# Loading small parameter vectors as rows and transposing them on TensorE, in an encoder layer on eight cores

## The chip, the cores and the metric

The kernel runs on the eight cores of one Trainium2 chip. Each core takes one sequence of the batch, and no core exchanges data with another. Every core has its own copy of all parameters in its inputs. The metric is device time in microseconds of the slowest core.

## The reference

One residual layer with three sub-layers, each between two RMS norms. Cut to what matters:

```python
h = rms_norm(x, norm_mix_pre)
q, k, v, u, gates = split(h @ w_in)                      # 512, 512, 512, 512, 2048 columns
gate_attn, gate_ssm = split(sigmoid(gates + b_gate))
o_attn = stick_breaking_attention(q, k, v)               # 8 heads x 64, causal
o_ssm  = s5_branch(u, a_re, a_im, log_dt, b, c, d_skip, w_glu, b_glu)
x += rms_norm((gate_attn * (o_attn @ w_ba) + gate_ssm * (o_ssm @ w_bs)) @ w_out, norm_mix_post)
x += rms_norm(memory_cross_attention(rms_norm(x, norm_xa_pre), rms_norm(mem, norm_mem)), norm_xa_post)
up = causal_conv3(rms_norm(x, norm_ffn_pre) @ w_up, conv_w) + conv_b
x += rms_norm((gelu(gate) * val) @ w_down, norm_ffn_post) # gate, val = split(up)
```

The sequence has 4096 rows of 1024 in float32. The small parameters that this change is about are four norm gains (1024 each), `b_gate` (2048), `b_glu` (512), `conv_w` (3 x 5632), `conv_b` (5632), `d` (512), and `a_re`, `a_im` (32 x 64 each). `s5_branch` first makes its matrices out of `a`, `log_dt`, `b` and `c`:

```python
lam_bar = exp((a_re + i a_im) * exp(log_dt))
b_bar = ((lam_bar - 1) / lam) * (b_re + i b_im)
```

## The kernel before

**Order.** Every instruction goes through a small framework (class `FW`): it keeps one list for each of PE, ACT, DVE, POOL and the queue SP in program order, and puts waits on semaphores ahead of an instruction for the buffers that it reads and writes. `FW.barrier` makes the engines wait for each other's last instruction, with `with_sp` also the queue SP; DMAs in flight are not waited for by it. All instructions are replayed in this order, so in the profile all have line 235.

**Start of the program.** Constants are made on POOL and DVE until about 5.5 us. Then POOL issues 27 DMAs (lines 508 to 516) that read the float32 weights from HBM and write them as bf16 to scratch in HBM: the casts. Each waits for the one two places before it, so two are in flight. Their order is `w_in` (4 pieces of 512 columns), `w_glu`, `w_ba`, `w_bs`, `w_in` (4 pieces), `w_out`, `wk`, `wv`, `wq`, `wo`, `up` (8 pieces) and `down` (3 pieces). `w_in` is cut by columns, in runs of 512 elements; `up` in runs of up to 768; the others are contiguous.

**Setup of the state-space part** (`ssm_setup`, called at line 518). SP loads `a_re`, `a_im`, `log_dt`, `b_re`, `b_im`, `c_re`, `c_im` (lines 1254 to 1278). ACT and DVE make sines and cosines from the first three; when `b` and `c` are there, DVE makes matrices from them, then PE and ACT the last ones (`Gm`, `BcRe`, `BcIm`). The setup uses the room of `kT`, `vtok` and the arena, and ends with a barrier.

**Small vectors** (lines 519 to 529). Only behind the setup does SP load the gains, biases, the convolution's weights and `d`, with an element a partition: `g.rearrange("o (k p) -> p (o k)", p=128)`. The four gain loads write one buffer, `gcols`, so that each waits for the one before; the same holds for the four of `dvec`.

**The tiles.** Eight tiles of 512 rows follow. For tile 0, SP loads `x` in four parts into `xres`; later tiles find theirs loaded at the end of the one before. Weights come from the bf16 scratch through a ring of three buffers of 1 MB (`ring_load`), in the order of use: a load waits for its cast and for the products that read the buffer before. Tile 0 starts with norm and transposes into `hT`, then the products with the four first `w_in` pieces (q, k, v as token rows, u). A barrier follows, and the attention stage, in which the steps of the state-space part are woven in on PE, DVE and ACT. In this stage POOL clears the two running sums R by `memset` (lines 952 and 953, at the first key block of each pair of heads), and DVE writes into R after the first block (line 964). POOL has nothing else to do in the tile up to there, but takes its instructions in order like the others: these memsets stand behind its 27 cast issues. Then come gates and branch projections, `w_out`, the cross-attention (with keys and values of the memory in tile 0) and the MLP.

Of the kernel before, what the change touches and what calls it, by code (L numbers as in the profile page):

```python
# [239 lines left out]
def build(ntiles=NTILES, dbg=None):  # L240
# [17 lines left out]
    g_ffn_pre = din("norm_ffn_pre", [1, D]); g_ffn_post = din("norm_ffn_post", [1, D])  # L258
# [11 lines left out]
    with contextlib.ExitStack() as st:  # L270
# [209 lines left out]
        with nc.allow_non_contiguous_dma(reason="small param layouts"):  # L480
# [28 lines left out]
            for (pname, parts) in pieces:  # L509
# [5 lines left out]
                ev_ = fw.dma("pool", lambda e, sv=sv, dv=dv: e.dma_start(out=dv, in_=sv), writes=[B("wbf_" + pname)], dsem=fw.new_dsem())  # L515
                cast_evs.append(ev_)

            ssm_setup(nc, fw, B, sb, ps, PSB, arena, locals())
            for i, g in enumerate([g_mix_pre, g_xa_pre, g_ffn_pre, g_mem]):
                fw.dma("sp", lambda e, i=i, g=g: e.dma_start(out=gcols[:, i, :], in_=g.rearrange("o (k p) -> p (o k)", p=128)),  # L520
                       writes=[B("gcols")], dsem=ds_misc)
            fw.dma("sp", lambda e: e.dma_start(out=bgate[:], in_=b_gate_d.rearrange("o (k p) -> p (o k)", p=128)), writes=[B("bgate")], dsem=ds_misc)
            fw.dma("sp", lambda e: e.dma_start(out=bglu[:], in_=b_glu_d.rearrange("o (k p) -> p (o k)", p=128)), writes=[B("bglu")], dsem=ds_misc)
            fw.dma("sp", lambda e: e.dma_start(out=convw[:], in_=cw_d.rearrange("t (c p) -> p t c", p=128)), writes=[B("convw")], dsem=ds_misc)
            fw.dma("sp", lambda e: e.dma_start(out=convb[:], in_=cb_d.rearrange("o (c p) -> p (o c)", p=128)), writes=[B("convb")], dsem=ds_misc)
            for i in range(4):
                fw.dma("sp", lambda e, i=i: e.dma_start(out=dvec[32 * i:32 * i + 32, :], in_=d_d.rearrange("o (q c) -> c (o q)", c=32)),
                       writes=[B("dvec")], dsem=ds_misc)
            fw.op("dve", lambda e: e.tensor_scalar(out=nbglu[:], in0=bglu[:], scalar1=-1.0, scalar2=None, op0=ALU.mult), reads=[B("bglu")], writes=[B("nbglu")])


        def rms_to_hT(ph, src, srcbuf, ntb, gi, dst, dstbuf):
            xn = sb(ph, "xn", [128, ntb, D], BF16)
# [690 lines left out]
def ssm_setup(nc, fw, B, sb, ps, PSB, arena, L):  # L1224
# [21 lines left out]
    with arena.scope() as ph:  # L1246
# [4 lines left out]
        lamR = sb(ph, "s_lamR", [128, 5, 16], F32); lamI = sb(ph, "s_lamI", [128, 5, 16], F32)  # L1251
        muR = sb(ph, "s_muR", [128, 4, 16], F32); muI = sb(ph, "s_muI", [128, 4, 16], F32)
        fR = sb(ph, "s_fR", [128, 16], F32); fI = sb(ph, "s_fI", [128, 16], F32)
        fw.dma("sp", lambda e: e.dma_start(out=are[:], in_=a_re_d.rearrange("(q g) p -> (g p) q", g=2)), writes=[B("s_are")], dsem=ds)
        fw.dma("sp", lambda e: e.dma_start(out=aim[:], in_=a_im_d.rearrange("(q g) p -> (g p) q", g=2)), writes=[B("s_aim")], dsem=ds)
        ldv = ldt_d.rearrange("o (q g) -> o g q", g=2)
        for g in range(2):
            fw.dma("sp", lambda e, g=g: e.dma_start(out=dt[64 * g:64 * g + 64, :], in_=ldv[0:1, g, :].to_broadcast([64, 16])), writes=[B("s_dt%d" % g)], dsem=ds)
# [171 lines left out]
```

How the kernel before makes its waits and increments, by code:

```python
    def replay(self, e, eng):  # L229
        for item in self.ops[e]:
            if item[0] == "wait":
                eng.wait_ge(item[1], item[2])
            else:
                name, a, k = item[1]
                inst = getattr(eng, name)(*a, **k)
                if item[2] is not None:
                    inst.then_inc(item[2], item[3])
```

## Time and profile before

| | us |
|---|---|
| median of 3 runs | 5825.43 |
| lowest, highest | 5819.23, 5968.6 |
| profiled execution | 5814.62 |
| its span on the slowest core (6) | 5812.5 |
| spans of the eight cores | 5791.4 to 5812.5 |
| busy in the span: PE, DVE, ACT, POOL | 3672.7, 2844.1, 2860.7, 332.5 |

The profile is of one execution. A span is from the first to the last instruction of a core, so it is a little shorter than the device time. Engines are PE (TensorE products), PEld (its weight loads), DVE (VectorE), ACT (ScalarE), POOL (GpSimd); SPq is the queue in which SP issues DMAs. A row with a time in it starts with the start in us from the span's start, then the length; for an SPq row the length is that of the issue, not of the transfer. In brackets stands how long the engine was idle before, and what ended that. The arena is one buffer that all temporary tiles share, so most of them read `arena`; during the setup `kT` and `vtok` are temporary room too.

### The profile page before, as it was taken

How to read it: one execution, taken by the hardware profiler on the slowest of the kernel's cores; microseconds unless marked ns; L12 is line 12 of the kernel's file. 1: busy time of each engine (PE TensorE's matmuls, PEld its weight loads, DVE VectorE, ACT ScalarE, POOL GpSimd, SP SyncE). 2: the span in 40 equal slices, each digit the busy share in tenths (PEclk: the TensorE clock that was granted, in tenths of full speed). 3: DMA queues.
4: the chain of work that ended last, by engine and by line, in shares of the span. 5: the costliest groups of instructions: out<-in, count | busy, mean ns of one | idle time of the engine just before them, and what ended most of it. 6: DMA issues, size and time to landing. Idle time of an engine off the chain costs nothing.

```text
span 5812.5 us, 76858 instructions; the slowest of 8 cores (5791.4 to 5812.5 us)
## 1 busy us (share of the span) xinstructions
PE 3672.7 (63%) x21424; PEld 1592.2 (27%) x21424; DVE 2844.1 (49%) x5083; ACT 2860.7 (49%) x4389; POOL 332.5 (6%) x812
## 2 busy tenths in 40 slices
PE   0004558556866677676766766777766667666667
PEld 0002233222332333223332232322332223322233
DVE  2305446563656373725565255653637436374246
ACT  0002235243535362564546544794639945389635
POOL 0000002000200020000100001000100001000002
PEclk9756778778887888798888988998889998899979
DMA  7991034102420232002410124002330013300023
GB/s 77 105 90 62 29 100 125 62 8 80 117 77 8 80 98 95 8 22 84 134 34 8 48 79 127 21 8 73 98 102 1 8 62 98 113 1 8 22 73 116
DMA packets 444247, 372.62 MB, mean 64 GB/s; under 512 B 50816, under 2 KB 431744, under 8 KB 443264
## 3 DMA queue, kind: packets, MB, share of 16 engines
q1 hardware_dynamic: 426448, 328.91, 18.8%
q0 software_dynamic: 17392, 38.80, 5.9%
q8 instruction: 193, 3.16, 0.2%
q14 instruction: 214, 1.75, 0.1%
HBM read 389.70 MB, written 55.57 MB: 77 GB/s over the span
## 4 chain that ended last, share of the span: by engine, by line
PE 34%; DVE 20%; ACT 19%; issue 14%; DMA 6%; SPq 2%; another core or an unknown queue 2%; POOL 2%; DVEq 1%; ACTq 1%; POOLq 0%
PE pp L235 34%; ACT arena L235 18%; DVE arena L235 17%; SPq L235 2%; POOL arena L235 2%; DMA xres<-x 1%; DVE xres L235 1%; DMA ring<-w_in_bf 1%; DMA out<-xres 1%; DMA ring<-w_out_bf 1%; DVEq L232 1%; DVE hT L235 1%; DMA ring<-w_ba_bf 1%; ACTq L232 1%
## 5 line engine op out<-in xcount | busy, mean ns | idle before, releaser
L235 ACT ACTIVATE arena<-pp 128x1024 bf16<-128x1024 f32 (+5 forms) x1866 | 1466.5, 806 | 1408.9 <-PE pp L235 1221.7
L235 PE MATMUL pp<-hT,ring 128*128 128x512 bf16 (+1 forms) x8960 | 1255.9, 349 | 146.1 <-DMA ring<-w_in_bf 90.5
L235 DVE TENSOR_TENSOR arena<-arena 128x1024 bf16<-128x1024 bf16 (+8 forms) x1400 | 793.2, 578 | 660.8 <-PE pp L235 455.4
L235 ACT ACTIVATE arena<-arena 128x1024 bf16<-128x1024 bf16 (+6 forms) x838 | 714.3, 853 | 290.5 <-DVE arena L235 175.2
L235 PEld LDWEIGHTS pp<-hT,ring 128*128 128x128 bf16 (+1 forms) x8960 | 603.4, 107 | 784.4 <-issue 273.1
L235 PE MATMUL pp<-ring,arena 128*128 128x512 bf16 x2464 | 603.1, 410 | 208.4 <-DVE arena L235 159.8
L235 PE MATMUL pp<-arena,kT 64*128 64x512 bf16 (+3 forms) x2304 | 451.9, 396 | 421.0 <-ACT arena L235 420.2
L235 DVE SCALAR_TENSOR_TENSOR arena<-arena,convw 128x512 f32<-128x512 f32 x704 | 528.4, 751 | 117.8 <-ACT arena L235 65.3
L235 PE MATMUL pp<-ident_bf,arena 128*128 128x128 bf16 x1040 | 118.3, 284 | 725.4 <-DVE arena L235 443.8
L235 PE MATMUL pp<-arena,ntri 128*128 128x512 bf16 (+3 forms) x1152 | 451.2, 397 | 0.0
L235 PE MATMUL pp<-arena,nones 128*128 128x512 bf16 (+2 forms) x1088 | 435.1, 401 | 1.0 <-DVE arena L235 0.7
L235 PEld LDWEIGHTS pp<-ring,arena 128*128 128x128 bf16 x2464 | 254.7, 104 | 549.8 <-issue 305.7
L235 DVE CAST arena<-pp 128x512 bf16<-128x512 f32 (+1 forms) x168 | 150.0, 893 | 348.2 <-PE pp L235 333.5
L235 PEld LDWEIGHTS pp<-arena,kT 64*128 64x128 bf16 x2304 | 124.2, 94 | 690.5 <-issue 676.2
L235 PEld LDWEIGHTS pp<-ident_bf,arena 128*128 128x128 bf16 x1040 | 90.7, 127 | 762.6 <-issue 759.4
L235 ACT ACTIVATE arena<-pp,convb,convw 128x512 f32<-128x512 f32 x352 | 273.8, 778 | 33.5 <-ACT arena L235 0.7
L235 POOL COPY arena<-halo 128x2 f32<-128x2 f32 x352 | 169.8, 482 | 1994.0 <-DVE hT L235 1847.3
L235 DVE RECIPROCAL arena<-arena 128x256 f32<-128x256 f32 (+2 forms) x162 | 230.6, 1423 | 102.0 <-ACT arena L235 88.1
L235 ACT ACTIVATE arena<-xres 128x1024 bf16<-128x1024 f32 x96 | 100.6, 1048 | 337.6 <-DMA xres<-x 323.5
L235 DVE TENSOR_TENSOR ssum<-ss 128x1 f32<-128x1 f32 x96 | 15.3, 159 | 503.8 <-ACT arena L235 503.8
L235 ACT ACTIVATE arena<-pp,bgate 128x512 f32<-128x512 f32 x128 | 87.2, 687 | 320.3 <-PE pp L235 320.2
L235 PE MATMUL pp<-arena,vtok 128*64 128x512 bf16 (+3 forms) x1152 | 236.8, 408 | 8.3 <-ACT arena L235 8.3
(132 smaller groups left out, 2951.8 us busy)
## 6 DMA issues: line engine op xcount, KB each, us to landing
ring<-up_bf SPq DMA_DIRECT2D x176, 512.0 KB, 3.9
ring<-w_in_bf SPq DMA_DIRECT2D x64, 1024.0 KB, 5.7
ring<-down_bf SPq DMA_DIRECT2D x32, 1024.0 KB, 5.6
xres<-x SPq DMA_DIRECT2D x32, 512.0 KB, 3.8
ring<-w_out_bf SPq DMA_DIRECT2D x16, 1024.0 KB, 7.0
ring<-wq_bf SPq DMA_DIRECT2D x16, 1024.0 KB, 7.3
ring<-wo_bf SPq DMA_DIRECT2D x16, 1024.0 KB, 5.8
out<-xres SPq DMA_DIRECT2D x32, 512.0 KB, 2.7
```

The costliest lines, as they stand in the source:

```text
L232: eng.wait_ge(item[1], item[2])
L235: inst = getattr(eng, name)(*a, **k)
```

## The change

The gains, `b_gate`, `b_glu` and `conv_b` come as 96 rows of 128 elements into a staging tile, `conv_w` as 88 and 44 rows, `d` as 16 rows (four copies of 32 columns side by side). Four transposes on PE bring them into one PSUM bank, three ACT copies from there to `pcols` (which `gcols`, `bgate`, `bglu` and `convb` now are views of), `convw` and `dvec`. This stands ahead of the setup and ends with a barrier of all engines and SP. `a_re` and `a_im` come as 16 rows of 128 and are transposed in the same way inside the setup. The loads of `log_dt`, `b` and `c` are the same as before.

```diff
-        gcols = sb(st, "gcols", [128, 4, 8], F32)
-        bgate = sb(st, "bgate", [128, 16], F32)
-        bglu = sb(st, "bglu", [128, 4], F32)
+        pcols = sb(st, "pcols", [128, 96], F32)
+        gcols = pcols[:, 0:32].rearrange("p (a b) -> p a b", a=4)
+        bgate = pcols[:, 32:48]
+        bglu = pcols[:, 48:52]
+        convb = pcols[:, 52:96]
...
+            with arena.scope() as php:
+                S1 = sb(php, "pS1", [96, 128], F32); S2 = sb(php, "pS2", [88, 128], F32)
+                S3 = sb(php, "pS3", [44, 128], F32); S4 = sb(php, "pS4", [16, 128], F32)
+                dsp = fw.new_dsem()
+                for i, g in enumerate([g_mix_pre, g_xa_pre, g_ffn_pre, g_mem]):
+                    fw.dma("sp", lambda e, i=i, g=g: e.dma_start(out=S1[8 * i:8 * i + 8, :], in_=g.rearrange("o (k p) -> (o k) p", p=128)), writes=[B("pS1_%d" % i)], dsem=dsp)
...
+                bp = 7
+                fw.op("pe", lambda e: e.transpose(out=ps[bp][:, 0:96], in_=S1[0:96, :], identity=ident_f[0:96, 0:96]),
+                      reads=[B("pS1_%d" % i) for i in range(7)] + [B("ident_f")], writes=[PSB[bp]], signal=False)
...
+                fw.op("act", lambda e: e.activation(out=pcols[:], in_=ps[bp][:, 0:96], func=AF.Copy), reads=[PSB[bp]],
+                      writes=[B("gcols"), B("bgate"), B("bglu"), B("convb")])
...
+                fw.barrier(with_sp=True)
             ssm_setup(nc, fw, B, sb, ps, PSB, arena, locals())
-            for i, g in enumerate([g_mix_pre, g_xa_pre, g_ffn_pre, g_mem]):
-                fw.dma("sp", lambda e, i=i, g=g: e.dma_start(out=gcols[:, i, :], in_=g.rearrange("o (k p) -> p (o k)", p=128)),
-                       writes=[B("gcols")], dsem=ds_misc)
...
-        fw.dma("sp", lambda e: e.dma_start(out=are[:], in_=a_re_d.rearrange("(q g) p -> (g p) q", g=2)), writes=[B("s_are")], dsem=ds)
+        Sa = sb(ph, "s_Sa", [16, 256], F32)
+        dsa = fw.new_dsem()
+        fw.dma("sp", lambda e: e.dma_start(out=Sa[:, 0:128], in_=a_re_d.rearrange("(q g) p -> q (g p)", g=2)), writes=[B("s_Sa0")], dsem=dsa)
...
+        fw.op("pe", lambda e: e.transpose(out=ps[6][:, 0:16], in_=Sa[0:16, 0:128], identity=ident_f[0:16, 0:16]), reads=[B("s_Sa0"), B("ident_f")], writes=[PSB[6]], signal=False)
```

On the queue SP, between the setup and the tiles, this is the difference (`d12` is the semaphore that the four gain loads share):

```order
-L235 DMA gcols<-norm_mix_pre 128x8x1 [waits c_act0,c_dve0,c_pe0]
-L235 DMA gcols<-norm_xa_pre 128x8x1 [waits d12]
-L235 DMA gcols<-norm_ffn_pre 128x8x1 [waits d12]
-L235 DMA gcols<-norm_mem 128x8x1 [waits d12]
-L235 DMA bgate<-b_gate 128x16x1
-L235 DMA bglu<-ssm_b_glu 128x4x1
-L235 DMA convw<-ffn_conv_w 128x132x1
-L235 DMA convb<-ffn_conv_b 128x44x1
-L235 DMA dvec<-ssm_d 32x16x1
-L235 DMA dvec<-ssm_d 32x16x1 [waits d12] x3
-L235 DMA xres<-x 128x1024 x4
+L235 DMA xres<-x 128x1024 [waits c_pe0,c_act0,c_dve0]
```

The loads of x now stand right behind the setup's own loads and its barrier. At the start of the program SP has this now:

```order
1 L235 DMA arena<-norm_mix_pre 8x128 [waits c_dve0,c_pool0]
2 L235 DMA arena<-norm_xa_pre 8x128
3 L235 DMA arena<-norm_ffn_pre 8x128
4 L235 DMA arena<-norm_mem 8x128
5 L235 DMA arena<-b_gate 16x128
6 L235 DMA arena<-ssm_b_glu 4x128
7 L235 DMA arena<-ffn_conv_b 44x128
8 L235 DMA arena<-ffn_conv_w 44x128 x3
9 L235 DMA arena<-ssm_d 16x32 x4
10 L235 DMA arena<-ssm_a_re 16x128 [waits c_pe0,c_act0,c_dve0,c_pool0]
11 L235 DMA arena<-ssm_a_im 16x128
12 L235 DMA arena<-ssm_log_dt 64x16x1 x2
```

Before, `a_re` and `a_im` stood first in the queue, as 128x16x1, with no wait between them and `log_dt`. On POOL nothing moves; from the last `up` cast on it has in both kernels:

```order
40 L235 DMA up_bf<-ffn_w_up 1024x512 [waits d38]
41 L235 DMA down_bf<-ffn_w_down 64x16384 [waits d39]
42 L235 DMA down_bf<-ffn_w_down 64x16384 [waits d40]
43 L235 DMA down_bf<-ffn_w_down 48x16384 [waits d41]
44 L235 MEMSET arena 128x1024 [waits c_pe0,c_act0,c_dve0]
45 L235 MEMSET arena 128x1024
```

The two memsets are those of R in tile 0.

## Rows read from the trace of the kernel before

**Rows 1.** Spans of the cores, with the mean granted TensorE clock.

```profile
core 3: 5791.4 us, clock 0.840
core 6: 5812.5 us, clock 0.846
```

**Rows 2.** Busy us by stretch, core 6: PE, PEld, DVE, ACT, POOL, clock, DMA share, GB/s.

```profile
0.00:50.00 50.00, 0.00 (x0) 0.00 (x0) 5.87 (x8) 0.00 (x0) 6.55 (x21) 1.00 0.68 63
250.00:300.00 50.00, 0.00 (x0) 0.00 (x0) 0.00 (x0) 0.00 (x0) 2.26 (x3) 0.50 1.01 103
```

**Rows 3.** SP's queue in order of time, core 6, and landing of the last vector.

```profile
7.63 23.33 SPq L235 DMA_DIRECT2D arena<-ssm_log_dt  x2
212.57 0.38 SPq L235 DMA_DIRECT2D gcols<-norm_mix_pre  x1
348.50 70.83 SPq L235 DMA_DIRECT2D convb<-ffn_conv_b  x1
433.38 2.55 SPq L235 DMA_DIRECT2D xres<-x  x4
dvec<-ssm_d SPq DMA_DIRECT2D x4, 2.0 KB, 4.4
```

**Rows 4.** The first loads of x on core 3.

```profile
409.47 1.90 SPq L235 DMA_DIRECT2D xres<-x  x4
```

**Rows 5.** Setup on DVE when `c_im` has landed, and a float32 transpose on PE.

```profile
137.57 1.29 DVE L235 TENSOR_TENSOR arena<-vtok,arena 128x512 f32<-128x512 f32 x2 [30.15 <-DMA arena<-ssm_c_im]
196.90 0.45 PE L235 MATMUL pp<-ident_f,kT 128*128 128x128 f32 x1 [1.43 <-DVE kT L235]
```

**Rows 6.** DMA queues (q0 casts, q1 SP) in 272:284, 368:400, 442:451: packets, MB, share; landings.

```profile
q0 software_dynamic: 795, 1.20, 89.7%
q1 hardware_dynamic: 758, 0.00, 8.1%
...
q0 software_dynamic: 147, 3.77, 99.3%
q1 hardware_dynamic: 147, 0.00, 0.5%
...
q1 hardware_dynamic: 2898, 3.24, 107.7%
...
gcols<-norm_mix_pre SPq DMA_DIRECT2D x1, 4.0 KB, 53.3
gcols<-norm_xa_pre SPq DMA_DIRECT2D x1, 4.0 KB, 26.6
gcols<-norm_ffn_pre SPq DMA_DIRECT2D x1, 4.0 KB, 21.8
```

**Rows 7.** POOL in order of time: core 6, then two rows of core 3.

```profile
81.41 0.51 POOL L235 DMA_DIRECT2D w_ba_bf<-w_branch_attn  x1 [29.28 <-DMA w_in_bf<-w_in]
147.71 0.51 POOL L235 DMA_DIRECT2D w_out_bf<-w_out  x1 [15.78 <-DMA w_in_bf<-w_in]
250.58 0.76 POOL L235 DMA_DIRECT2D up_bf<-ffn_w_up  x1 [18.58 <-DMA wo_bf<-xa_wo]
380.49 0.51 POOL L235 DMA_DIRECT2D down_bf<-ffn_w_down  x1 [19.71 <-DMA down_bf<-ffn_w_down]
492.07 1.84 POOL L235 MEMSET arena<- 128x1024 bf16 x2 [111.07 <-DVE arena L235]
...
115.69 0.50 POOL L235 DMA_DIRECT2D w_out_bf<-w_out  x1 [9.31 <-DMA w_in_bf<-w_in]
348.11 0.51 POOL L235 DMA_DIRECT2D down_bf<-ffn_w_down  x1 [17.93 <-DMA down_bf<-ffn_w_down]
```

**Rows 8.** The product with the fourth `w_in` piece ends; DVE's first write of R.

```profile
474.43 0.36 SPq L235 DMA_DIRECT2D ring<-w_ba_bf  x1
491.16 0.36 SPq L235 DMA_DIRECT2D ring<-w_in_bf  x1
507.38 0.22 DVE L235 COPY arena<-arena 128x256 bf16<-128x256 bf16 x1
```

More of the change, by code:

```diff
@@ L294, in build @@
         nbglu = sb(st, "nbglu", [128, 4], F32)
-        gcols = sb(st, "gcols", [128, 4, 8], F32)
-        bgate = sb(st, "bgate", [128, 16], F32)
-        bglu = sb(st, "bglu", [128, 4], F32)
+        pcols = sb(st, "pcols", [128, 96], F32)
[3 more added lines that the diff above has]
+        convb = pcols[:, 52:96]
         convw = sb(st, "convw", [128, 3, 44], F32)
-        convb = sb(st, "convb", [128, 44], F32)
         halo = sb(st, "halo", [128, 44, 2], F32)
@@ L516, in build @@
                 cast_evs.append(ev_)
-            ssm_setup(nc, fw, B, sb, ps, PSB, arena, locals())
-            for i, g in enumerate([g_mix_pre, g_xa_pre, g_ffn_pre, g_mem]):
-                fw.dma("sp", lambda e, i=i, g=g: e.dma_start(out=gcols[:, i, :], in_=g.rearrange("o (k p) -> p (o k)", p=128)),
-                       writes=[B("gcols")], dsem=ds_misc)
-            fw.dma("sp", lambda e: e.dma_start(out=bgate[:], in_=b_gate_d.rearrange("o (k p) -> p (o k)", p=128)), writes=[B("bgate")], dsem=ds_misc)
@@ L523, in build @@
[L523 to L528, printed above, removed]
@@ L529, in build @@
-            fw.op("dve", lambda e: e.tensor_scalar(out=nbglu[:], in0=bglu[:], scalar1=-1.0, scalar2=None, op0=ALU.mult), reads=[B("bglu")], writes=[B("nbglu")])
+            with arena.scope() as php:
[4 more added lines that the diff above has]
+                    fw.dma("sp", lambda e, i=i, g=g: e.dma_start(out=S1[8 * i:8 * i + 8, :], in_=g.rearrange("o (k p) -> (o k) p", p=128)), writes=[B("pS1_%d" % i)], dsem=dsp)
+                fw.dma("sp", lambda e: e.dma_start(out=S1[32:48, :], in_=b_gate_d.rearrange("o (k p) -> (o k) p", p=128)), writes=[B("pS1_4")], dsem=dsp)
+                fw.dma("sp", lambda e: e.dma_start(out=S1[48:52, :], in_=b_glu_d.rearrange("o (k p) -> (o k) p", p=128)), writes=[B("pS1_5")], dsem=dsp)
+                fw.dma("sp", lambda e: e.dma_start(out=S1[52:96, :], in_=cb_d.rearrange("o (c p) -> (o c) p", p=128)), writes=[B("pS1_6")], dsem=dsp)
+                cwv = cw_d.rearrange("t (c p) -> t c p", p=128)
+                for t in range(2):
+                    fw.dma("sp", lambda e, t=t: e.dma_start(out=S2[44 * t:44 * t + 44, :], in_=cwv[t]), writes=[B("pS2_%d" % t)], dsem=dsp)
+                fw.dma("sp", lambda e: e.dma_start(out=S3[:, :], in_=cwv[2]), writes=[B("pS3")], dsem=dsp)
+                for i in range(4):
+                    fw.dma("sp", lambda e, i=i: e.dma_start(out=S4[:, 32 * i:32 * i + 32], in_=d_d.rearrange("o (q c) -> (o q) c", c=32)), writes=[B("pS4_%d" % i)], dsem=dsp)
+                bp = 7
+                fw.op("pe", lambda e: e.transpose(out=ps[bp][:, 0:96], in_=S1[0:96, :], identity=ident_f[0:96, 0:96]),
+                      reads=[B("pS1_%d" % i) for i in range(7)] + [B("ident_f")], writes=[PSB[bp]], signal=False)
+                fw.op("pe", lambda e: e.transpose(out=ps[bp][:, 96:184], in_=S2[0:88, :], identity=ident_f[0:88, 0:88]),
+                      reads=[B("pS2_0"), B("pS2_1"), B("ident_f")], writes=[PSB[bp]], signal=False)
+                fw.op("pe", lambda e: e.transpose(out=ps[bp][:, 184:228], in_=S3[0:44, :], identity=ident_f[0:44, 0:44]),
+                      reads=[B("pS3"), B("ident_f")], writes=[PSB[bp]], signal=False)
+                fw.op("pe", lambda e: e.transpose(out=ps[bp][:, 228:244], in_=S4[0:16, :], identity=ident_f[0:16, 0:16]),
+                      reads=[B("pS4_%d" % i) for i in range(4)] + [B("ident_f")], writes=[PSB[bp]], signal=True)
+                fw.op("act", lambda e: e.activation(out=pcols[:], in_=ps[bp][:, 0:96], func=AF.Copy), reads=[PSB[bp]],
+                      writes=[B("gcols"), B("bgate"), B("bglu"), B("convb")])
+                fw.op("act", lambda e: e.activation(out=convw[:].rearrange("p t c -> p (t c)"), in_=ps[bp][:, 96:228], func=AF.Copy), reads=[PSB[bp]], writes=[B("convw")])
+                fw.op("act", lambda e: e.activation(out=dvec[:], in_=ps[bp][:, 228:244], func=AF.Copy), reads=[PSB[bp]], writes=[B("dvec")])
+                fw.op("dve", lambda e: e.tensor_scalar(out=nbglu[:], in0=bglu[:], scalar1=-1.0, scalar2=None, op0=ALU.mult), reads=[B("bglu")], writes=[B("nbglu")])
+                fw.barrier(with_sp=True)
@@ L1253, in ssm_setup @@
         fR = sb(ph, "s_fR", [128, 16], F32); fI = sb(ph, "s_fI", [128, 16], F32)
-        fw.dma("sp", lambda e: e.dma_start(out=are[:], in_=a_re_d.rearrange("(q g) p -> (g p) q", g=2)), writes=[B("s_are")], dsem=ds)
-        fw.dma("sp", lambda e: e.dma_start(out=aim[:], in_=a_im_d.rearrange("(q g) p -> (g p) q", g=2)), writes=[B("s_aim")], dsem=ds)
+        Sa = sb(ph, "s_Sa", [16, 256], F32)
+        dsa = fw.new_dsem()
+        fw.dma("sp", lambda e: e.dma_start(out=Sa[:, 0:128], in_=a_re_d.rearrange("(q g) p -> q (g p)", g=2)), writes=[B("s_Sa0")], dsem=dsa)
+        fw.dma("sp", lambda e: e.dma_start(out=Sa[:, 128:256], in_=a_im_d.rearrange("(q g) p -> q (g p)", g=2)), writes=[B("s_Sa1")], dsem=dsa)
+        fw.op("pe", lambda e: e.transpose(out=ps[6][:, 0:16], in_=Sa[0:16, 0:128], identity=ident_f[0:16, 0:16]), reads=[B("s_Sa0"), B("ident_f")], writes=[PSB[6]], signal=False)
+        fw.op("pe", lambda e: e.transpose(out=ps[6][:, 16:32], in_=Sa[0:16, 128:256], identity=ident_f[0:16, 0:16]), reads=[B("s_Sa1"), B("ident_f")], writes=[PSB[6]], signal=True)
+        fw.op("act", lambda e: e.activation(out=are[:], in_=ps[6][:, 0:16], func=AF.Copy), reads=[PSB[6]], writes=[B("s_are")])
+        fw.op("act", lambda e: e.activation(out=aim[:], in_=ps[6][:, 16:32], func=AF.Copy), reads=[PSB[6]], writes=[B("s_aim")])
         ldv = ldt_d.rearrange("o (q g) -> o g q", g=2)
```

## The prediction

> **What bounds the kernel now.** I read the spans of the cores first, then the busy time in stretches of 50 us, then the instructions of the queue SP, of PE, DVE and POOL in order of time, and last the packets of the two DMA queues in chosen stretches.
>
> The tiles take 5380 of the 5812 us. On core 6 the first load of x is issued at 433.4 [rows 3] and the core ends at 5812.5 [rows 1], 5379 us later; on core 3 it is 409.5 [rows 4] and 5791.4, 5382 us. So a start that is earlier by some time ends earlier by the same time, and all of this change lies ahead of the tiles. From 250 to 300 us, as in the 100 us behind, PE, DVE and ACT do nothing at all while the DMA engines are full [rows 2]. SP shows why: the setup of the state-space part ends at 212.6, and from there SP issues `gcols` to `dvec`, until 433.4 [rows 3]: 220.8 us in which nobody computes. The four `gcols` loads follow each other because each waits for the one before; `convb` is stuck 70.8 us at issue behind `convw`.
>
> What the DMA engines are full of are the 27 casts of weights that POOL issues, two in flight. Here is the point on which the sum rests. From 272 to 284 us the casts moved 795 packets and SP's queue 758; from 368 to 400 us it was 147 and 147 [rows 6]. **The engines take one packet of each queue in turn**, whatever its size. A cast packet is of 1.5 KB in the first stretch (1.20 MB / 795) and of 32 KB in the second (3.77 MB make 115 of the 147, the others are small). With such packets a turn costs 4.4 us (32 x 16 engines x 0.993 / 115). A 4-byte element waits for its turn as long as a row of a kilobyte.
>
> **What goes.** The twelve strided loads behind the setup (by their shapes 4096 + 2048 + 512 + 16896 + 5632 + 2048 = 31,232 elements of 4 bytes, each a packet) and the 4096 packets of `a_re`, `a_im` ahead of it. What they cost on the path is the 220.8 us, plus the front of the setup: SP is held 23.3 us at `log_dt` [rows 3], until 31.0, while the `a_re` and `a_im` packets drain.
>
> **What comes.** 14 loads of whole rows: 8 x 4 + 16 + 4 + 44 + 88 + 44 + 64 = 292 packets, then a transpose stage and a barrier that SP, DVE, ACT and PE all wait for before the setup. Issue 14 x 0.38 = 5.3 us (the price of one `gcols` issue [rows 3]), from 5.7 to 11. The busiest engine has about 26 of the packets, at 0.24 us a turn (12 x 16 / 795 [rows 6]) 6 us, most of it beside the issue; landing adds some 4 us (`dvec`, alone on the engines, 4.4 [rows 3]). Four transposes at 0.45 us (f32, [rows 5]), an ACT table load of 1.28 and three copies at about 0.3, one DVE op: 4 us. `log_dt` then is issued at about **20**, and not held: its packets start 11 us earlier than the 31.0 of before. Bounds: 4 us earlier or 15. Queued behind the new barrier are SP's `b_re` ... `c_im`, and DVE's four memsets (5 us, done before their loads get their turn). The two added 16-row transposes of `a` land at about 25 and `log_dt` is later anyway: nothing. I keep the rest of the setup as it was and shift it: `c_im` lands at 137.6 - 11 = 126.6 and the DVE stretch of 75.0 us (137.57 to 212.57, [rows 3, 5]) ends at **201.6**.
>
> **What the 220.8 us turn into.** Were the engines free, the tiles would start 232 us earlier. They are not: now x and the first weights, not vectors, meet the casts.
>
> Casts. POOL's issue of `w_out` comes at 147.7, the last `w_out` to `wo` cast lands at 250.6 (+102.9), the last cast is issued at 380.5 (+232.8); on core 3 115.7 and 348.1 (+232.4) [rows 7]: past `w_out` the casts have their own fixed time. With the front 11 us earlier `w_out` is issued at 137 and the 32 KB phase ends at **240**.
>
> Loads of x. 512 packets, 32 an engine. From 201.6 to 240 at 4.4 us a turn: 9 turns, a good quarter. The other 23 at some 0.5 us (a turn as below, and a packet four times as long): 12 us, so all of x is there at **252**.
>
> Weights. One `gcols` load is 64 turns an engine and took 26.6 and 21.8 us [rows 6]; less about 4 us of landing that is 0.28 to 0.35 a turn, I take 0.32. A weight load of 1 MB is 64 turns as well, of 1 KB packets, that cost 9 x 16 x 1.077 / 2898 = 0.054 us [rows 6]: 64 x 0.374 = **24 us** for each, where alone it is 64 x 0.054 = 3.5. Bounds: that, and 35 if the slowest engine takes 0.55 a turn. The four that q, k, v and u need land at 276, 300, 324, 348. The last product of them takes 491.2 - 474.4 = 16.8 us [rows 8]: 365. Before it ended at 491.2.
>
> POOL. It works in order, and behind its 27 cast issues stands the memset of R for the attention. DVE first writes R at 507.4, 16.2 us into the stage [rows 8]; before, POOL was free at 381 and idle 111 us, so this wait cost nothing. Now it is due at 365 + 16 = 381. The last cast is issued at 137 + 232.8 = 370, plus what x and weights take from the casts (23 x 0.2 + 352 x 0.054 = 23 us an engine; 352 are the turns of the four loads and of the next 1.5 MB), less the share of the tiny packets in that phase (8.1% of about 110 us = 9): 384, and with 1.84 us of memset **386**. So POOL is late by 5 us next to the weights, and DVE goes on at 386 instead of 507.4: **121 us earlier**. Weights of later groups, `w_glu` and on, are wanted 160 us into the stage, past the last cast: nothing.
>
> **A rule against the turns.** The Trainium skill, "DMA: Bandwidth & Descriptors", section "Queues, rings and completion order", says that an engine drains a whole packet of some 9 to 17 descriptors from one queue before it switches. By that a weight load would be 8 turns and the term of 24 us nearly go; POOL's gate would still hold the sum at 386, and the third rival below could not happen. The equal counts in this trace speak against it for SP's queue, so I go by the trace.
>
> **The sum.** 5814.6 (time of the profiled execution, span 5812.5) - 121 = **5694**. The median of the three runs is 5825.4, 0.2% above; I stay with the profiled one. 2% of this kernel's time, 116.5 us, is about what a measurement tells from no change.
>
> **Forecast, chance 0.60:** the above; its own range is 5665 to 5725 (the shift of 4 to 15 us, the weight load at 15 to 30 us).
>
> **Rival 1, 0.20: the casts run ahead too.** On core 3 `w_out` is issued at 115.7 already. If without the `a` packets core 6 gets there, the 32 KB phase ends at 219, x at 233, the weights are through at 329 + 16.8 + 16.2 = 362 and POOL at 116 + 233 + 14 + 2 = 365: 142 us, 5672. For it: POOL waits 29.3 us, until 81.4, for a `w_in` cast that runs beside the `a` and `log_dt` packets [rows 7]. Against: `log_dt` and `b` stay.
>
> **Rival 2, 0.08: the setup's loads come no earlier**, since `log_dt` and `b`, not `a`, are what drags. Then all dates shift by the 11 us: 110 us, 5705.
>
> **Rival 3, 0.10: starvation.** The weight loads lose more than one packet a turn, or the slowest engine takes 0.6 us and more; the fourth load then lands only when the casts are through, about 415: 415 + 16.8 + 16.2 = 448, 59 us, 5756. It needs 40 us a load; `norm_mix_pre`, half in the 32 KB phase, took 53 us [rows 6].
>
> **Rival 4, 0.02: slower.** The place is TensorE in the tiles. It does 3673 us of busy work at a mean granted clock of 0.846, and before it the clock was granted 1.00 with PE idle, then 0.50 from 250 [rows 1, 2]. If idle time earned clock for later, an early start would pay it back: each 1% of clock is at most 37 us, so from 0.846 to below 0.818 it would eat the 121 us, and at 0.80 the kernel is at 5694 + 200 = 5890. Against: the clock was already at 0.50 while PE idled, and core 3 starts 24 us before core 6 at 0.840 and keeps every one of them.
>
> **The numbers.** The range takes in the forecast, rivals 1 and 2 and most of rival 3: 5650 to 5755. More than 116.5 us are gained in rival 1 and in 0.6 of the forecast: 0.20 + 0.36 = 0.56 faster; 0.42 within; 0.02 slower.
>
> **What would show it.** SP's first load of x near 200 and not 433; q1 packets to `convw` and the like gone from 212 on; x and `w_in` loads with some 20 to 30 us to landing where they had 8 and 12; PE with gaps that end on `ring`; DVE or PE waiting for POOL right after POOL's last cast issue; 5380 us from there as before. I am wrong if weight loads in the cast phase take under 10 us (the turns are not one for one), if `c_im` lands at 137 again, or if the tiles' own time is no longer 5380.

## The result, and the profile after

The changed kernel takes 5777.33 us in the median of its ten runs (5716.22 to 5888.86), the kernel before, beside it on the same chip, 5843.91 us (5819.23 to 5968.6). The ratio is 0.985, 95% interval [0.98, 0.99]. In some executions of either kernel one die's cores get a lower clock and take some per cent longer; such runs are left out of the ratio, but they are in the medians. Four of the ten lie at 5716 to 5738, and five of before's ten at 5819 to 5828; lowest against lowest it is 103 us, 1.8%. I had predicted 5694, in a range of 5650 to 5755.

The profiled execution took 5778.4 us, span 5776.8 on core 1. First the spans of the cores, then busy us by stretch on core 1 (PE, PEld, DVE, ACT, POOL, then clock, DMA share, GB/s).

```profile
core 1: 5776.8 us, clock 0.827
core 5: 5700.5 us, clock 0.834
```

```profile
0.00:50.00 50.00, 1.38 (x6) 0.93 (x6) 6.04 (x9) 2.37 (x6) 7.02 (x22) 1.00 0.67 66
216.00:250.00 34.00, 0.00 (x0) 0.00 (x0) 0.00 (x0) 0.28 (x1) 0.75 (x1) 0.53 0.94 120
250.00:300.00 50.00, 14.78 (x64) 6.99 (x64) 9.02 (x10) 8.69 (x19) 2.25 (x3) 0.54 1.03 153
416.00:944.00 528.00, 352.69 (x1523) 153.09 (x1523) 269.74 (x489) 195.07 (x365) 37.22 (x94) 0.70 0.25 76
```

The same view of the kernel before, core 6, for the stretch that answers to the last one:

```profile
507.00:1020.00 513.00, 319.89 (x1536) 145.08 (x1536) 270.53 (x490) 196.47 (x366) 36.02 (x94) 0.76 0.24 73
```

The stretch from 250 to 300, in which nobody computed [rows 2], now has 14.8 us of PE in it, at a granted clock of 0.54. From the first write of R to the point at the end of tile 0 where SP loads the next tile's x (issued at 1020.7 before, at 944.4 now) it took 513 us at a clock of 0.76 before, and 528 at 0.70 now.

SP's queue on core 1 in order of time, which answers to [rows 3]:

```profile
11.20 2.15 SPq L235 DMA_DIRECT2D arena<-ssm_d  x4
27.85 0.31 SPq L235 DMA_DIRECT2D arena<-ssm_a_re  x1
28.78 1.92 SPq L235 DMA_DIRECT2D arena<-ssm_log_dt  x2
30.80 17.58 SPq L235 DMA_DIRECT2D vtok<-ssm_b_re  x1
123.31 3.02 SPq L235 DMA_DIRECT2D arena<-ssm_c_im  x1
216.43 2.05 SPq L235 DMA_DIRECT2D xres<-x  x4
```

x is issued at 216.4 instead of 433.4, 217 us earlier (slowest core against slowest core). PE shows what became of that, core 1 again: the added transposes, then the products of tile 0 with the four `w_in` pieces.

```profile
24.38 1.01 PE L235 MATMUL pp<-ident_f,arena 96*128 96x96 f32 x4 [24.38 <-DMA arena<-ssm_d]
...
284.08 10.73 PE L235 MATMUL pp<-hT,ring 128*128 128x512 bf16 x32 [16.02 <-DMA ring<-w_in_bf]
303.49 9.83 PE L235 MATMUL pp<-hT,ring 128*128 128x512 bf16 x32 [8.68 <-DMA ring<-w_in_bf]
322.27 10.48 PE L235 MATMUL pp<-ring,hT 128*128 128x512 bf16 x32 [8.95 <-DMA ring<-w_in_bf]
342.97 5.27 PE L235 MATMUL pp<-hT,ring 128*32 128x128 bf16 x173 [10.22 <-DMA ring<-w_in_bf]
```

Each group of products waits for its weights. Then POOL and DVE of core 1, answering to [rows 7, 8]:

```profile
146.91 0.50 POOL L235 DMA_DIRECT2D w_out_bf<-w_out  x1 [9.62 <-DMA w_in_bf<-w_in]
252.68 0.75 POOL L235 DMA_DIRECT2D up_bf<-ffn_w_up  x1 [18.18 <-DMA wo_bf<-xa_wo]
413.32 0.51 POOL L235 DMA_DIRECT2D down_bf<-ffn_w_down  x1 [19.38 <-DMA down_bf<-ffn_w_down]
413.88 1.84 POOL L235 MEMSET arena<- 128x1024 bf16 x2
```

```profile
DVE arena L235 <- POOL arena L235: 29.3, 1, 29.3
```

The last line is of the view of waits (engine and buffer, releaser, us in all, times, longest) in 216 to 420 us. POOL issues its last cast at 413.3, clears R, and DVE, which has waited 29.3 us for that, goes on at 415.8. Before it did so at 507.4 and POOL had been free for 111 us [rows 7, 8]. So 217 us at the start of tile 0 have become 92 at this point. The DMA queues in 300 to 345 us (packets, MB, share) and landings in 216 to 375 us say why:

```profile
q0 software_dynamic: 2609, 3.94, 72.7%
q1 hardware_dynamic: 2587, 2.60, 30.1%
...
ring<-w_in_bf SPq DMA_DIRECT2D x5, 1024.0 KB, 62.6
xres<-x SPq DMA_DIRECT2D x4, 512.0 KB, 41.5
```

2609 packets of the casts and 2587 of SP's queue: one for one again, now with rows of weights where the vectors' elements were in [rows 6].

### The profile page after: what moved, and what is told of

Read it like the earlier page. It is cut to its first block, busy times and chain, and to the rows that moved or that the text cites. A ratio compares the mean times of both kernels' runs of the same rounds, so it can differ in the third digit from the quotient of the medians.

```text
span 5776.8 us, 76892 instructions; the slowest of 8 cores (5700.5 to 5776.8 us)
## 1 busy us (share of the span) xinstructions
PE 3783.6 (65%) x21430; PEld 1618.6 (28%) x21430; DVE 2842.4 (49%) x5083; ACT 2863.9 (50%) x4394; POOL 324.8 (6%) x812
## 4 chain that ended last, share of the span: by engine, by line
PE 34%; ACT 19%; DVE 18%; issue 14%; DMA 11%; POOL 2%; DVEq 1%; ACTq 1%; SPq 0%; POOLq 0%
PE pp L235 34%; ACT arena L235 19%; DVE arena L235 17%; DMA up_bf<-ffn_w_up 2%; POOL arena L235 2%; DMA w_in_bf<-w_in 1%; DMA ring<-w_in_bf 1%; DVE xres L235 1%; DMA ring<-w_out_bf 1%; DMA xres<-x 1%; DMA out<-xres 1%; DMA down_bf<-ffn_w_down 1%; DMA wq_bf<-xa_wq 1%; DMA wk_bf<-xa_wk 1%; DVEq L232 1%
## 5 line engine op out<-in xcount | busy, mean ns | idle before, releaser
L235 ACT ACTIVATE arena<-pp 128x1024 bf16<-128x1024 f32 (+6 forms) x1868 | 1466.9, 805 | 1486.8 <-PE pp L235 1305.8
L235 PE MATMUL pp<-hT,ring 128*128 128x512 bf16 (+1 forms) x8960 | 1316.0, 358 | 189.2 <-DMA ring<-w_in_bf 131.8
L235 PEld LDWEIGHTS pp<-hT,ring 128*128 128x128 bf16 (+1 forms) x8960 | 618.6, 109 | 871.0 <-issue 484.1
L235 PE MATMUL pp<-ring,arena 128*128 128x512 bf16 x2464 | 625.1, 421 | 190.6 <-DVE arena L235 134.6
L235 ACT ACTIVATE arena<-pp,pcols,convw 128x512 f32<-128x512 f32 x352 | 273.8, 778 | 34.3 <-ACT arena L235 1.9
L235 ACT ACTIVATE arena<-pp,pcols 128x512 f32<-128x512 f32 (+1 forms) x132 | 89.1, 680 | 345.9 <-PE pp L235 341.8
L235 DVE TENSOR_TENSOR arena<-arena,pp 128x512 f32<-128x512 f32 x128 | 87.9, 687 | 330.3 <-ACT arena L235 236.2
```

What stands on the lines that cost most here:

```text
L235: inst = getattr(eng, name)(*a, **k)
```

## The experiments

Beside each group of experiments the kernel before was run again on the same chip. Its lowest time was 5819.2 us beside the changed kernel, 5811.9 beside e1 to e4, 5812.7 beside e5 to e8 and 5820.0 beside e9 to e11. So lowest times of different groups can be compared to some 8 us.

**e1: the changed kernel once more.** The profiled execution lost some 55 us behind the gate to a lower clock. Is that the change's doing?

> The changed kernel, unaltered, once more, beside the kernel before on one chip. In the first profile of it the attention of tile 0 went on at 416 us instead of 507, 91 us earlier, but the core ended only 36 us earlier, since the tiles took 5361 us from there instead of 5305, at a mean granted clock of 0.827 instead of 0.846. Theory A (the clock of that one execution was low, the change has no part in it): a profile with a clock at 0.84 or above has 5305 to 5320 us from the first write of R to the end, and the time is 5715 to 5740, ratio 0.980 to 0.985. Theory B (the earlier start lowers the clock of the first tiles): clock in 400 to 1600 us stays at 0.70 to 0.73 in this profile too, where the kernel before has 0.76 to 0.79, and the time is 5770 to 5785.

Measured: median 5848.26 (5718.33 to 5892.93), ratio 0.9884 [0.9791, 0.9976]; the lowest run is in the expected 5715 to 5740, the ratio above the expected 0.985. In its profile the cores 4 to 7 had a granted clock of 0.848 to 0.851. Lines of core 7: its span, DVE's first write of R, and two stretches in the form of the table above:

```profile
core 7: 5716.5 us, clock 0.851
...
405.16 0.23 DVE L235 COPY arena<-arena 128x256 bf16<-128x256 bf16 x1 [30.46 <-POOL arena L235]
...
405.00:918.00 513.00, 318.15 (x1523) 144.23 (x1523) 270.19 (x489) 195.43 (x365) 37.29 (x95) 0.76 0.27 78
400.00:1600.00 1200.00, 757.94 (x4482) 349.60 (x4483) 624.09 (x1128) 456.20 (x833) 79.25 (x195) 0.78 0.25 75
```

5716.5 - 405.2 = 5311 us from this write to the end. Before it was 5812.5 - 507.4 = 5305 [rows 1, 8]; in the profiled execution after, 5776.8 - 415.8 = 5361. The same program gives 5311 at a clock of 0.851 and 5361 at 0.827, so the 50 us belong to the execution and not to the change. The rest of tile 0 takes 513 us at a clock of 0.76 here, as before, and in 400 to 1600 us the clock is 0.78, where the kernel before has 0.77 and the first profile of the changed kernel 0.70. That speaks for Theory A. The first write of R is at 392 to 405 on the eight cores here, at 370 to 416 in the other profile and at 481 to 507 before; DVE waits 22 to 32 us for POOL on the cores of both.

**e2: R of tile 0 is cleared by DVE.** This takes the wait for POOL away and leaves the casts alone.

```diff
-fw.op("pool", lambda e: e.memset(Rb[0][:], 0.0), writes=[B("R0")])
+fw.op("dve" if ti == 0 else "pool", lambda e: e.memset(Rb[0][:], 0.0), writes=[B("R0")])
```

(and R1 in the same way)

> The changed kernel with R cleared by DVE and not by POOL in tile 0. Theory: POOL's 27 cast issues gate the attention. DVE waited 29.3 us for POOL on the slowest core; with the wait gone the attention goes on at about 386 to 390 us, and the time is 15 to 29 us less than the changed kernel's of the same call. Rival: the weights in the ring or the DMA engines hold the stage anyway (the casts go on to 430), then no more than 5 us are gained, and the idle time turns up in front of another instruction of the stage.

Measured: 5749.24 (5696.18 to 5843.36), ratio 0.984 [0.9773, 0.9906]; the profiled execution 5699.76. The first write of R comes at 366 to 383 us on the eight cores, and no wait for POOL stands before it. Lowest against lowest that is 20 us under the changed kernel (22 under e1, which ran beside it), within the 15 to 29 expected. Ratios alone would not show it, their intervals overlap; what shows it is that the wait is gone from the profile and the write comes 22 to 26 us sooner at either end than in e1. POOL's place in the queue behind the casts was the gate, by 22 to 32 us, not by the 5 that I had.

**e3: only `a_re`, `a_im` as rows,** the vectors as before.

```diff
 # setup of before, but:
-fw.dma("sp", ... out=are[:], in_=a_re_d.rearrange("(q g) p -> (g p) q", g=2) ...)
-fw.dma("sp", ... out=aim[:], in_=a_im_d.rearrange("(q g) p -> (g p) q", g=2) ...)
+Sa = sb(ph, "s_Sa", [16, 256], F32)   # two loads of 16 rows, two transposes, two ACT copies
```

> The kernel before with only a_re and a_im loaded as rows and transposed; the vectors are loaded as before, behind the setup. My prediction said that without the 4096 packets of a the setup ends 11 us earlier or more; here nothing else is added ahead of it, so by that theory c_im lands 10 to 25 us before the 137.6 of before and the setup ends at 188 to 202. Rival: the log_dt and b packets set the pace, and the setup ends within 5 us of before's (187 to 212 over the cores). For the time both expect little, 0 to -15 us: convw's 16896 packets still take turns with the casts and are through only when the casts are.

Measured: 5881.05 (5819.86 to 5994.82), ratio 1.0021 [0.9981, 1.0062]: no change. SP is no longer held at `log_dt`, on core 3 of this kernel:

```profile
6.57 1.41 SPq L235 DMA_DIRECT2D arena<-ssm_log_dt  x2
8.08 16.03 SPq L235 DMA_DIRECT2D vtok<-ssm_b_re  x1
```

`b_re` is issued 23 us sooner than before (8.1, where 7.63 + 23.33 = 31.0 [rows 3]). `c_im` is there at 108 to 122 us on the eight cores, 116 in the mean, against 112 to 138 and 125 in the mean before: the 23 us bring 9 in the mean. (The changed kernel, e1 and e2, whose starts are the same, have means of 129, 129 and 130, so 9 us are more than executions differ by.) On the slowest core `c_im` is there at 121.9 and the setup ends at 197, in the range of my theory; but in the mean less than half of what the issue gained arrives at `c_im`. The time stays, since SP loads x at 420 to 433 us, behind the vectors, as before (409 to 433).

**e4: only the vectors as rows,** `a` as before.

```diff
 # change of the vectors kept, in the setup:
-Sa = sb(ph, "s_Sa", [16, 256], F32) ...
+fw.dma("sp", ... out=are[:], in_=a_re_d.rearrange("(q g) p -> (g p) q", g=2) ...)
+fw.dma("sp", ... out=aim[:], in_=a_im_d.rearrange("(q g) p -> (g p) q", g=2) ...)
```

> The changed kernel with a_re and a_im loaded as before, an element a partition: only the vectors' part of the change. If the a packets cost turns at the front, the setup ends 11 us or more later than in the changed kernel, w_out's cast is issued up to 10 us later, and the time is 5 to 20 us above the changed kernel's. If log_dt and b set the pace, it is within 5 us of it. Either way nearly all of the gain over the kernel before, some 80 to 105 us, is here.

Measured: 5817.71 (5767.82 to 5915.3), ratio 0.9927 [0.99, 0.9953]. Core 0 of its profile:

```profile
37.19 18.02 SPq L235 DMA_DIRECT2D arena<-ssm_log_dt  x2
142.12 50.83 SPq L235 DMA_DIRECT2D arena<-ssm_c_im  x1
339.20 2.52 SPq L235 DMA_DIRECT2D xres<-x  x4
```

My expectation missed by far: 5 to 20 us for the `a` part, and it is 49 (lowest 5767.8 against 5718.3 in e1). The barrier starts the 4096 packets of `a` at 26 instead of 6 us. `b` and `c` then fall into the phase of the 32 KB casts, where SP is held 50.8 us at the last `c_im`, and x starts at 339 on this core instead of 197 (339 to 363 on the eight cores, 176 to 216 in the changed kernel). Alone the `a` part is worth nothing in time, with the vectors it is worth 49 us: it pays for the barrier.

**e5: `log_dt` as one row to all partitions,** in the changed kernel, for the two loads of an element each.

```diff
-fw.dma("sp", ... out=dt[64*g:64*g+64, :], in_=ldv[0:1, g, :].to_broadcast([64, 16]) ...)   # g = 0, 1
+fw.dma("sp", ... out=dtw[:], in_=ldt_d[0:1, :].to_broadcast([128, 32]) ...)
```

> The changed kernel with log_dt loaded as one row of 32 for each of 128 partitions (128 packets of 128 bytes) and its odd and even columns picked by the two ACT exponentials, in place of 2048 elements. Theory: log_dt sets the pace of the front, since its packets drain at only some 50 in a us and b and c wait behind them in SP's queue; then c_im lands 20 to 35 us earlier than in the changed kernel (122 to 139 over the cores), the setup ends that much earlier, the cast of w_out is issued 5 to 25 us earlier, and the time is 10 to 25 us less. Rival: the casts' own straggling or the 4096 b packets set the pace; then c_im lands within 8 us of where it did and the time stays.

Measured: 5718.89 (5683.61 to 5840.05), ratio 0.9788 [0.9714, 0.9863]. `c_im` lands at 81 to 105 us on the eight cores, 94 in the mean, where the changed kernel has 129 in the mean, and everything behind shifts with it, the casts too: `w_out` is issued at 103 to 121 (110 to 147 in the changed kernel). The lowest run is 33 us under the changed kernel's, or 26 if each is taken against the kernel before beside it; I had expected 10 to 25. Two rows of core 3, the casts and the gate:

```profile
109.94 0.50 POOL L235 DMA_DIRECT2D w_out_bf<-w_out  x1 [7.68 <-DMA w_in_bf<-w_in]
...
375.76 0.23 DVE L235 COPY arena<-arena 128x256 bf16<-128x256 bf16 x1 [27.91 <-POOL arena L235]
```

The 2048 element packets of `log_dt` were the larger part of what paced the front: 35 us go with them, where the earlier issue of e3 brought 9. My second rival had named them.

**e6: casts in 1 KB packets.** e2, and the contiguous casts from `w_out` on are cut into column halves, so that a packet is 512 elements and not 32 KB.

```diff
-pieces.append((k, [(rows512(wsrc[k]), rows512(wbf[k]))]))
+for h_ in range(2):
+    pieces.append(("%s_%d" % (k, h_), [(wsrc[k][:, 512*h_:512*h_+512], wbf[k][:, 512*h_:512*h_+512])]))
```

> The kernel with R cleared by DVE in tile 0, and besides with w_out, wk, wv, wq, wo and down cast in column halves, in packets of 1 KB where it were 32 KB. Theory of one packet a turn: x, issued at about 215 in what is now no 32 KB phase, is there 10 to 15 us later, the four weight loads follow at 12 to 20 us each, and DVE first writes R at 320 to 340 where it was 366 to 383; time 35 to 55 us less than with the cast pieces as they were. Rival: the engines are shared by bytes or by time, not by packets; then the size of a cast packet makes no difference and the first write of R moves by less than 10 us.

Measured: 5672.44 (5663.77 to 5729.99), ratio 0.9729 [0.9664, 0.9793]. The first write of R is at 323 to 351 us, on the latest cores past the expected 340. x is there 19 to 27 us after its issue, not the 10 to 15 expected, but it had taken 39 to 53 in e2. DVE on core 3, e2 and then e6:

```profile
368.51 0.23 DVE L235 COPY arena<-arena 128x256 bf16<-128x256 bf16 x1
```

```profile
327.59 0.23 DVE L235 COPY arena<-arena 128x256 bf16<-128x256 bf16 x1
```

The casts move the same bytes, only their packets are smaller, and the lowest time falls by another 32 us, a little short of the 35 to 55 expected. What a turn costs is set by the other queue's packet. The smaller packets have a price that nobody waited for here: from `w_out` to the last issue the casts now take 272 to 291 us, in e2 257 to 266.

**e7: casts held back.** e2, and POOL issues the casts from `w_out` on only behind a wait for the ring's buffer 0. I meant the fourth weight load; but where the wait stands only three loads have been issued, and the last one into buffer 0 is the first.

```diff
-for (pname, parts) in pieces:
+for (pname, parts) in pieces[:11]:
 ...
+    issue_loads(3)                # tile 0, ahead of the products
 ...
+    # tile 0, behind the first group of products
+    fw._wait("pool", RB[0].w)     # three loads issued: this is the first
+    for (pname, parts) in pieces[11:]: ...   # the same issues
```

> The kernel with R cleared by DVE in tile 0, and besides with the casts from w_out on held back on POOL until the fourth weight load of tile 0 has landed. Theory: the casts in flight are what x and the first weights wait for. Then x lands within 8 us of its issue at 200 to 216, the weights take 3 to 6 us each, DVE first writes R at 275 to 300, and the time is 70 to 100 us less than with R on DVE alone. The held casts end at 480 to 510, before w_out (wanted about 240 us into the stage) and up (about 320). Rival: the held casts come too late for a ring load of tile 0; then the idle time turns up in front of products with w_ba, w_out, wk or up, and less than 40 us are gained.

Measured: 5720.52 (5701.94 to 5743.73), ratio 0.9813 [0.9762, 0.9865]: missed. The lowest run is 6 us above e2's, and R is written at 381 to 394 us, where I had 275 to 300. The hold ended before the fourth weight load was issued (at 234.5 us on core 5). On that core: POOL's issue of `w_out`, the landing of the fourth load, PE's wait in 230 to 460 us, and the two queues in 270 to 274.4 us:

```profile
225.18 0.50 POOL L235 DMA_DIRECT2D w_out_bf<-w_out  x1 [104.53 <-DVE hT L235]
...
ring<-w_in_bf SPq DMA_DIRECT2D x1, 1024.0 KB, 104.7
...
PE pp L235 <- DMA ring<-w_in_bf: 91.3, 1, 91.3
...
q0 software_dynamic: 16, 0.52, 104.2%
q1 hardware_dynamic: 16, 0.02, 1.3%
```

So the miss measured the disputed cost by itself: one load of 1 MB beside casts of 32 KB packets took 104.7 us and kept PE 91. The last two lines show the turns singly: in 4.4 us the 16 engines took 16 packets of 32 KB and 16 of 1 KB, one each. In 272 to 276 us it is 16 and 16 again, in 290 to 294.4 us 15 and 15, and each of the 18 packets of SP's queue that start in 270 to 276 us is followed by one of 32 KB within 0.08 us. An estimate from the turns comes close to the landing at 339.2: 20 turns of 4.4 us until the 32 KB phase ends at 324.7 (POOL's issue when `wo` has landed), then 44 of 0.284 us (worked out below) end at 337.

**e9: held until the fourth load has landed.** e7 with the wait one group later, where four loads have been issued and the last one into buffer 0 is the fourth; `issue_loads(3)` is left out.

> The kernel of the held casts once more (first write of R on VectorE, casts from w_out on held back), but held until the fourth weight load (u) has landed, so that all four loads of the first stage run without 32 KB packets. If one-for-one turns with 32 KB packets set the time of these loads, each takes 3 to 6 us on the engines where it took 19 to 20, x is there within 8 us of its issue at 200 to 216, the first write of R falls to 275 to 300 us instead of 366 to 383 (or 390 where the fourth load met the casts), and the undisturbed time to 5610 to 5630. Rival: the casts come too late for tile 0 (w_out, wk and up are then held back behind them) and a new wait on the ring of 30 us or more appears later in tile 0, with a time of 5650 or more.

Measured: 5695.22 (5663.56 to 5795.93), ratio 0.973 [0.966, 0.9801]. Core 3: landings in 195 to 245 us, then of the fourth weight load alone (issued in 226 to 228 us), DVE's first write of R, and PE's wait for weights in 300 to 560 us.

```profile
ring<-w_in_bf SPq DMA_DIRECT2D x4, 1024.0 KB, 11.2
xres<-x SPq DMA_DIRECT2D x4, 512.0 KB, 5.6
...
ring<-w_glu_bf SPq DMA_DIRECT2D x1, 512.0 KB, 97.9
...
ring<-w_in_bf SPq DMA_DIRECT2D x1, 1024.0 KB, 5.3
```

```profile
292.01 0.23 DVE L235 COPY arena<-arena 128x256 bf16<-128x256 bf16 x1
```

```profile
PE pp L235 <- DMA ring<-w_in_bf: 46.5, 2, 35.9
```

x lands in 5.6 us where it took 41.5, and the first write of R is at 276 to 313 us, where I had 275 to 300: this half of the expectation held but for the latest cores. The time is 5664 and not 5610 to 5630, since the rival held too. `w_glu`, of half a megabyte, now takes 97.9 us behind the held casts, and PE waits 46.5 us for weights later in tile 0.

**e8 and e10: all of it together.** e5, e6 and e7 make e8; e5, e6 and e9 make e10.

> All of it together: R on DVE in tile 0, casts from w_out on held back, in 1 KB packets, and log_dt as rows. If the parts are independent, the first write of R is at 250 to 280 us and the time 85 to 125 us less than with R on DVE alone, 5575 to 5615, the lowest of all here. If the casts in 1 KB packets are slower as casts (97 GB/s where the large ones make 110), tile 0 waits for up or down, and it is no better than holding alone.

> All that helped together, with the hold until the fourth weight load landed: log_dt as one row to all partitions, casts from w_out on in 1 KB packets, R written on VectorE. Expected: first load of x at 165 to 185 us, first write of R at 235 to 260 us (257 to 273 where the fourth load met the casts), undisturbed time 5575 to 5600 against 5597 to 5620. Rival: the held casts are late for tile 0 and the time stays at 5600 to 5620, with waits on the ring behind the R write.

Measured: e8 5620.85 (5597.34 to 5664.78), ratio 0.9649 [0.9585, 0.9713], first write of R at 257 to 278 us. e10 5603.36 (5599.35 to 5742.91), ratio 0.9595 [0.9548, 0.9642], R at 232 to 276. Both lowest times are in the range that I had for them, e10's at its upper end, and its R comes up to 16 us past my 260. The intervals overlap and the lowest times are 2 us apart; which of the two is better stays open. Core 3 of e10 still waits for weights in 250 to 560 us:

```profile
PE pp L235 <- DMA ring<-w_in_bf: 34.7, 2, 28.9
```

Both beat the changed kernel by 117 to 119 us, lowest against lowest (112 and 118 if each is taken against the kernel before beside it).

**e11: SP waits for the last two casts before it loads x.** This removes the overlap with the casts and keeps the change.

```diff
 if ti == 0:
+    for ev_ in cast_evs[-2:]:
+        fw._wait("sp", ev_)
     for tb in range(4):   # loads of x
```

> The changed kernel with one wait more: SyncE does not load x until the last two casts have landed. It tells what the casts take when nothing runs beside them, and what the tiles' first stage gains by starting in the midst of them. By my account of the cast queue the last cast is issued 225 to 235 us after w_out (257 to 266 in the changed kernel), so at 365 to 385 us, x is loaded at 390 to 405, each weight load takes under 6 us, the first write of R comes at 450 to 465 (changed kernel 390 to 416), and the time is 40 to 60 us above the changed kernel: 5760 to 5780 undisturbed. Rival: sharing the engines gains nothing, since bytes are bytes: then the time is within 10 us of the changed kernel's 5718.

Measured: 5792.36 (5787.97 to 5878.06), ratio 0.9914 [0.9884, 0.9944]. POOL, SP and DVE of core 3:

```profile
134.26 0.50 POOL L235 DMA_DIRECT2D w_out_bf<-w_out  x1 [5.71 <-DMA w_in_bf<-w_in]
366.81 0.51 POOL L235 DMA_DIRECT2D down_bf<-ffn_w_down  x1 [18.18 <-DMA down_bf<-ffn_w_down]
```

```profile
397.96 1.77 SPq L235 DMA_DIRECT2D xres<-x  x4
```

```profile
467.95 0.22 DVE L235 COPY arena<-arena 128x256 bf16<-128x256 bf16 x1
```

With nothing beside them the casts take 366.8 - 134.3 = 232.5 us from `w_out` to the last issue. Before, with the vectors' packets beside them, it was 232.8 and 232.4 [rows 7]. Over the eight cores it is 230.6 to 234.6 here and 231.6 to 236.9 before: thousands of element packets slowed the casts by some 1 us in the mean. x is issued at 396 to 401 us, as expected. R is written at 467 to 472, up to 7 us past my range, and the time is 8 us above it: I had put 60 us between x and R, and it is 70 to 73. The lowest run is 72 us above the changed kernel's. So, lowest against lowest, the change gains 32 us (5820.0 - 5788.0) when tile 0 waits for the casts, and the other 71 or so come from starting it in the midst of them.

## Why the prediction was wrong, step by step

The mechanism held: the vectors left the path, tile 0 met the casts, and POOL's memset behind the 27 cast issues became the gate. The sizes of three terms were off, and the sum had no term for the clock that an execution is granted.

| step | predicted | measured, core 1 |
|---|---|---|
| barrier passed, `log_dt` issued | 20 | 28.8 |
| `c_im` there | 126.6 | 140.6 |
| x issued | 201.6 | 216.4 |
| `w_out` cast issued | 137 | 146.9 |
| 32 KB phase ends | 240 | 252.7 |
| four weight loads | 276, 300, 324, 348 | 284, 303, 322, 343 |
| U product ends | 365 | 369.6 |
| last cast issued | 384 | 413.3 |
| R written | 386 | 415.8 |
| from there to the end | 5305 | 5361 (5311 on core 7 of e1) |

**The front, mis-sized: 11 us sooner, measured 0.** The barrier comes at 27.9 and not at 20, because `ssm_d` lands only at 24.4: issued until 13.4, it takes 11 us beside the casts, not the 4.4 of [rows 3], where the engines were free. So `b_re` is issued at 30.8, where it was 31.0. The other half of the step was wrong too: I passed a shift of the issue on to `c_im` in full. In e3 23 us of earlier issue moved `c_im` by 9 in the mean, and `log_dt` as a row moved it by 35 (e5). Over the eight cores `c_im` came 4 us later with the change in the mean (129, before 125). This is the outcome of rival 2, which I gave 0.08. The cores differ more than the change moves them: on core 5 of the same profile `c_im` was there at 101.1 and POOL issued its last cast at 367.0.

**What x and the weights cost the casts, mis-sized: 14 us, measured 33.6** (413.3 - 146.9 = 266.4, against 232.8). Two errors add up. I priced their packets at 0.054 us, from a stretch without casts. Beside casts a packet takes 16 x 45 x 0.301 / 2587 = 0.084 us; with it my own count of turns gives 23 x 0.2 + 352 x 0.084 = 34. And I gave back 9 us for the element packets that are gone; e11 shows that they had cost the casts some 1 us.

**The weight loads, mis-sized the other way.** From one load to the next it is 19.4, 18.8 and 20.7 us; I had 24. A turn is 0.084 + 16 x 45 x 0.727 / 2609 = 0.284 us, 64 turns 18.2. I had taken 0.32 for the cast's turn alone, out of the `gcols` landings, which hold more than turns; the packet counts of [rows 6] had given 0.24. This error hid part of the late start, so that the U product ended within 5 us of my 365. POOL was then not late by 5 us but by 29, and e2 shows that it decides.

The first two together put the gate on core 1 at 415.8 instead of 386: 92 us gained there, where I had 121. That is 30 of the 84 us by which the profiled execution missed 5694. The larger part, some 55 us, lies behind the gate: my sum left the time from the first write of R to the end as it was, 5305 us, and in this execution it was 5361, at a clock of 0.827 where [rows 1] has 0.846; e1 shows that it is not the change that lowers it. The lowest run has 5716, inside my range and 22 us above the sum; there the gain is 5819.2 - 5716.2 = 103 us. Of my signs of being wrong two came: `c_im` no earlier than 137, and not 5380 us from the first load of x but 5560. The second was badly chosen, since my own sum already made it 5490.

**Rivals.** Rival 1, casts that run ahead, is to be seen on core 5 alone. Rival 3, starvation, did not happen: 20 us a load, where it needs 40. Its mechanism is real though, and e7 shows it at 105 us for one load. It did not bite since the 32 KB phase ended at 252.7, before the weights were due. Rival 4, the clock: the idle stretches were no credit, the same program ends 50 us apart, and from R to the end the cores 4 to 7 of e1 need 5296 to 5313 us, the eight cores before 5305 to 5316. What lowered the clock in the profiled execution these runs do not show.

**The rule against the turns.** The Trainium skill, "DMA: Bandwidth & Descriptors", section "Queues, rings and completion order", has an engine drain a whole packet of some 9 to 17 descriptors before it switches queues. The prediction took the equal counts as speaking against it, and worked out 8 short turns for a weight load. Neither follows: two queues that both send nine rows in their turn come out equal as well, and a load of 64 rows an engine then waits for as many packets of the casts as with single turns. What can tell them apart is the order within a few turns, and there the trace disagrees with the page where the casts' packets are 32 KB: 16 and 16 packets on 16 engines in 4.4 us, in several such stretches, and not in bunches (e7). That takes a packet of the profile, here one row, for one descriptor. For the casts of 1.5 KB the counts (2609 and 2587) do not tell, and the sum is the same by either.

## What to carry to other kernels

Ask of work that is taken off a start-up path what will stand there instead, and price it in the traffic that it will meet, not in a stretch where the engines were free. With two DMA queues that take turns packet by packet, the larger packets of a background copy set the time of every small load beside it; cut them to the size of the urgent ones, or hold them back, before touching the small loads. Both have a price: the casts in smaller packets took longer themselves (e6), and held casts came late for the next weights (e9). And look at what stands on an engine behind a list of DMA issues: a memset of 2 us held DVE for 22 to 32.

## What the runs showed of the hardware

Packets of 4 bytes beside the casts were all but free for the casts. With 7340 of them (before, core 3, 206 to 340 us) the cast sequence took 232.4 us, and without any 232.5 (e11). Packets of 1 KB were not: the sequence took 266.4 us with x and the weights beside it. The other way round, one load of 1 MB took 104.7 us from issue to landing beside 32 KB packets (e7) and 5.3 with no casts (e9); beside packets of 1.5 KB loads in a row followed each other at 19 to 21 us. The two queues of before, core 3, in 206 to 340 us:

```profile
q0 software_dynamic: 8413, 14.03, 96.8%
q1 hardware_dynamic: 7340, 0.03, 6.5%
```

A small load is also late by its place in the queue rather than by its size: 2048 packets of `log_dt`, 8 KB in all, delayed the setup by some 35 us (e5).
